# A hybrid decoder step: convolution sums and branch products in PSUM banks, sample taps as products over chunks, layer norm inside branch XA

**Profile.** One profiled execution on the slowest core, in us unless ns is written; L12 is line 12 of the kernel. 1 busy time (PEld: TensorE's weight loads), 2 busy tenths in 40 slices (PEclk: granted clock), 3 DMA queues, 4 the chain that ended last, 5 costly groups with the idle time before them and its releaser, 6 DMA issues. The chain is left out here.

```text
span 3039.2 us, 60028 instructions
## 1 busy us (share of the span) xinstructions
PE 2704.8 (89%) x19546; PEld 2649.1 (87%) x19546; DVE 1926.3 (63%) x3651; ACT 1380.6 (45%) x2673; POOL 2237.4 (74%) x1819
## 2 busy tenths in 40 slices
PE   7778889999878999999987777899998789999997
PEld 6778879999867999999887777799997689999997
DVE  5699952797487345333676998429966863443336
ACT  4543344444423455555645433444443234455555
POOL 5676656799766878888766765568987678788886
PEclk9888989999999999999999999999999999999999
DMA  4334544445311555555443345444552125555554
GB/s 159 116 113 129 138 118 151 145 146 159 110 42 58 164 156 165 180 166 165 140 141 116 110 131 136 127 138 146 159 158 84 42 78 165 153 166 181 166 165 130
DMA packets 126240, 411.02 MB, mean 135 GB/s; under 512 B 20016, under 2 KB 24496, under 8 KB 125360
## 3 DMA queue, kind: packets, MB, share of 16 engines
q1 hardware_dynamic: 120160, 403.38, 43.3%
q10 hardware_dynamic: 5968, 6.22, 1.0%
HBM read 403.32 MB, written 6.22 MB: 135 GB/s over the span
## 5 line engine op out<-in xcount | busy, mean ns | idle before, releaser
L542 POOL TENSOR_TENSOR w_low<-raw,w_high 128x512 fp32r<-128x512 f32 x1450 | 1991.3, 1382 | 660.0 <-ACT w_high L863 584.0
L863 ACT ACTIVATE w_high<-raw 128x512 fp32r<-128x512 f32 x1266 | 796.7, 633 | 1166.0 <-PE bank L610 1158.6
L608 PE MATMUL bank<-xn_high,w_high 128*128 128x288 f32 x3456 | 1045.9, 303 | 74.8 <-POOL w_low L542 44.6
L609 PE MATMUL bank<-xn_low,w_high 128*128 128x288 f32 x3456 | 1031.8, 299 | 0.0
L610 PE MATMUL bank<-xn_high,w_low 128*128 128x288 f32 x3456 | 1027.6, 297 | 0.0
L608 PEld LDWEIGHTS bank<-xn_high,w_high 128*128 128x128 f32 x3456 | 661.2, 191 | 86.2 <-POOL w_low L542 53.9
L1512 DVE TENSOR_TENSOR c_lo<-acts,c_hi 128x288 fp32r<-128x288 f32 x352 | 380.9, 1096 | 448.0 <-ACT c_hi L1063 448.0
L610 PEld LDWEIGHTS bank<-xn_high,w_low 128*128 128x128 f32 x3456 | 662.1, 192 | 0.0
L609 PEld LDWEIGHTS bank<-xn_low,w_high 128*128 128x128 f32 x3456 | 661.7, 191 | 0.4
L608 PE MATMUL bank<-c_hi,w_high 128*128 128x288 f32 x2048 | 609.0, 297 | 10.0 <-DVE c_lo L1512 9.9
L610 PE MATMUL bank<-c_hi,w_low 128*128 128x288 f32 x2048 | 605.7, 296 | 0.0
(11 more groups left out here) (232 smaller groups left out, 2776.3 us busy)
## 6 DMA issues: line engine op xcount, KB each, us to landing
raw<-w_u SPq DMA_DIRECT2D x256, 512.0 KB, 3.5
raw<-w_v SPq DMA_DIRECT2D x256, 512.0 KB, 3.5
raw<-w_in_t SPq DMA_DIRECT2D x136, 512.0 KB, 3.5
raw<-w_q SPq DMA_DIRECT2D x32, 512.0 KB, 3.5
raw<-w_ab SPq DMA_DIRECT2D x32, 256.0 KB, 2.7
raw<-w_c SPq DMA_DIRECT2D x16, 512.0 KB, 3.6
raw<-w_out_t SPq DMA_DIRECT2D x16, 512.0 KB, 3.6
raw<-w_first SPq DMA_DIRECT2D x12, 512.0 KB, 3.6
```

The lines of the kernel that those rows point to most:

```text
L542: nc.gpsimd.tensor_tensor(w_low[slot][:, :, :], raw[s][:, 4 * half:4 * half + 4, :], w_high[slot][:, :, :].bitcast(F32), ALU.subtract)\
L608: nc.tensor.matmul(out, high, m_high, start=start, stop=False)
L609: nc.tensor.matmul(out, high, m_low, start=False, stop=False)
L863: A(w_high[2 * (s % 2) + half][:, :, :], raw[s][:, 4 * half:4 * half + 4, :], ACT.Copy)\
```

**Old kernel.**

| what | value |
|---|---|
| time, median of 3 runs | 3039.2 us (3033.11 to 3041.23) |
| the profiled execution: its own time, and its span | 3041.36 us, 3039.2 us |
| PE, busy share of the span | 2704.8 us, 89% |
| POOL (GpSimd) | 2237.4 us, 74% |
| DVE (VectorE) | 1926.3 us, 63% |
| ACT (ScalarE) | 1380.6 us, 45% |
| TensorE clock granted, mean | 0.959 |

**Task.**

```python
u  = rmsnorm(x) @ w_in              # columns for A, B, C, D and four gates
ya = b_gate * conv3(c_gate * xv)
yb = pool(u_b) @ w_grp * scale
xconv = conv4(xc) + b_conv          # RG-LRU: r, ig from xconv by head
h  = scan(a * h + sqrt(1 - a**2) * ig * xconv);  yc = h * gelu(yg)
c  = conv31(val * sigmoid(gate)) + b_conv;  yd = silu(layernorm(c))
m  = g0 * (ya @ w_pa) + g1 * (yb @ w_pb) + g2 * (yc @ w_pc) + g3 * (yd @ w_pd)
x += m @ w_out
x += peer(rmsnorm(x))
```

**Patch.** The running sums of the convolutions of C, D and A move from SBUF into halves of PSUM banks; the last tap writes the result to SBUF. The sample columns are no longer convolved tap by tap: for each output column one multiplication over all chunks, samples and taps, and one reduction over the taps. Branch products XC and XA are formed in PSUM banks, gates have a buffer of their own instead of sharing that of yg, and the last sums (DP) stay in PSUM with the high part copied by ScalarE. C's convolution stands ahead of the softplus chain, its split goes out in four parts, and one reciprocal of the recurrence is replaced by a product. A's convolution is divided among the merges of XB; the remaining taps of D go in pairs into the merges of XC, and the layer norm's sums and square stand inside XA. The diff, cut to its core and with its indentation shortened:

```diff
-p_b, y_a, prod = over("p_b", "p_b", CA), over("y_a", "y_a", CA), over("prod", "prod", 4)
+p_b, y_a = over("p_b", "p_b", CA), over("y_a", "y_a", CA)
 y_b = over("y_b", "p_b", CA)
 wins = [place(f"win{i}", offs["d_gate"] + i * 512, [row("b")])[:, :] for i in range(2)]
-gates = over("gates", "yg", KC)
+prod_flat = place("prod_flat", offs["prod"], [4 * T])[:, :]
+yb_flat = place("yb_flat", offs["yb_high"], [CA * T])[:, :]
+gates = place("gates", NKEYS * T, [KC, T])[:, :, :]
...
-        pe.wait_ge(pooled if s == 0 else c_conv, 1)
+        if s == 0:
+            pe.wait_ge(pooled, 1)
+            pe.wait_ge(c_conv, 1)
         high, low = pair[src]
         for k0, wh, wl, count in halves("S", 0, s):
             k0 += 4 * (s == 3)
             for k in range(4):
+                if s > 0 and k % 2 == 0:
+                    pe.wait_ge(c_conv, (k0 + k) // 2 + 1)
...
+    def branch_pairs(name, src, g):
+        turn = BRANCHES[name][1]
+        for s in range(0, RING, 2):
+            pe.wait_ge(evacuated, 2 * g + (EVAC[name] + s // 2 - 1))
+            tile(name, g, s, res[s], "x", evac=False)
+            pe.wait_ge(y_ready, turn + 1)
+            pe.wait_ge(gates_free, 2 * g + (KC * turn + s // 2 + 1))
+            tile(name, g, s + 1, res[5 + s], src, evac=False)
...
-    branch("XA", "a")
+    branch_pairs("XA", "a", 0)
+    pe.wait_ge(d_conv, 1)
+    ln_sum(cd, ln_sum1)
+    with pe.Fori(1, 3) as g:
+        branch_pairs("XA", "a", g)
+    pe.wait_ge(ln_squared, 1)
+    ln_sum(d_gate, ln_sum2)
+    branch_pairs("XA", "a", 3)
...
-        if s == LN_TILES[0]:
-            pe.wait_ge(d_conv, 1)
-            for k in range(CA):
-                last = nc.tensor.matmul(res[4], ones[:, :], cd[:, k, :], start=(k == 0), stop=(k == CA - 1))
-            last.then_inc(ln_sum1, 1)
+        if s == 1:
+            pe.wait_ge(merges_done, 1)
...
+    for g in range(2):
+        branch_group("XA", g)
+    act.wait_ge(ln_centred, 1)
+    A(d_gate, cd, ACT.Square).then_inc(ln_squared, 1)
+    branch_group("XA", 2)
+    branch_group("XA", 3, WIDTH["DG"][:2])
...
+    def merged_high(c):
+        act.wait_ge(chunk_summed, c + 1)
+        A(m_high[:, c, :], bank[4 + c % RING][:, 0:T], ACT.Copy).then_inc(chunk_high, 1)
+    m_high = pair["merged"][0]
+    for g in range(2):
+        for s in range(RING):
+            ahead("DP", g, s, WIDTH["DP"][:2] if g == 0 else (8, 8))
+            if 4 * g + s > 0:
+                merged_high(4 * g + s - 1)
+    merged_high(KC - 1)
...
+    def conv_tap(m, sums, out, bias):
         e, n = ext[m], CHUNKS[m]
         col = PCOL["conv_" + m]
-        def tap(j):
+        def tap(j, last=False):
             for c in range(n):
                 w = par[:, bass.ds(j * n + (col + c), 1)]
                 pr = e[:, c, bass.ds(j, TP)]
-                sa = w4[:, :, bass.ds(j, TS)]
+                if isinstance(j, int) and j == 0:
                     b = pcol(bias, c) if bias else 0.0
-                    did(V.tensor_scalar(o_p, pr, w, b, ALU.mult, ALU.add))
-                    did(V.tensor_scalar(o_s, sa, w, b, ALU.mult, ALU.add))
+                    did(V.tensor_scalar(sums[c], pr, w, b, ALU.mult, ALU.add))
                 else:
-                    did(V.scalar_tensor_tensor(o_p, pr, w, o_p, ALU.mult, ALU.add))
-                    did(V.scalar_tensor_tensor(o_s, sa, w, o_s, ALU.mult, ALU.add))
+                    did(V.scalar_tensor_tensor(out[:, c, 0:TP] if last else sums[c], pr, w, sums[c],
+                                               ALU.mult, ALU.add))
         return tap
+    def conv_samples(m, out, bias, scratch, spot):
+        n, taps = CHUNKS[m], CONV[m]
+        e = ext[m][:, :, PAD[m] + TP:row(m)].rearrange("p c (b w) -> p c b w", b=NB)
+        col = PCOL["conv_" + m]
+        w, b = spot[:, 0:taps * n], spot[:, taps * n:taps * n + n]
+        did(V.tensor_copy(w, par[:, col:col + taps * n]))
+        if bias:
+            did(V.tensor_copy(b, pcol(bias, 0, n)))
+        settle()
+        w = w.rearrange("p (j c) -> p c j", c=n).unsqueeze(2).to_broadcast([P, n, NB, taps])
+        size = n * NB * taps
+        sets = max(1, min(TS, 1152 // size))
+        product = [scratch[:, i * size:(i + 1) * size].rearrange("p (c b j) -> p c b j", c=n, b=NB)
+                   for i in range(sets)]
+        s_out = by_seq_all(out)
+        for t0 in range(0, TS, sets):
+            for t in range(t0, t0 + sets):
+                did(V.tensor_tensor(product[t - t0], e[:, :, :, t:t + taps], w, ALU.mult))
             settle()
+            for t in range(t0, t0 + sets):
+                did(V.tensor_reduce(s_out[:, :, :, t], product[t - t0], AX.X, ALU.add))
+            settle()
+        if bias:
+            for t in range(TS):
+                did(V.tensor_tensor(s_out[:, :, :, t], s_out[:, :, :, t],
+                                    b.unsqueeze(2).to_broadcast([P, n, NB]), ALU.add))
+            settle()
...
+    dve.wait_ge(evacuated, EVAC["C"] + 8)
+    c_tap = conv_tap("c", [bank[4 + c // 2][:, c % 2 * TP:(c % 2 + 1) * TP] for c in range(CC)], xconv,
+                     "conv_c_b")
+    for j in range(CONV["c"]):
+        c_tap(j, j == CONV["c"] - 1)
+        settle()
+    conv_samples("c", xconv, "conv_c_b", yb_flat, bank[4])
+    xc_high, xc_low = pair["xconv"]
+    for c in range(0, CC + 2, 2):
+        if c < CC:
+            did(V.tensor_copy(xc_high[:, c:c + 2, :], xconv[:, c:c + 2, :]))
+        if c > 0:
+            dve.wait_ge(v_step, steps.n - (c < CC))
+            V.tensor_tensor(xc_low[:, c - 2:c, :], xconv[:, c - 2:c, :],
+                            xc_high[:, c - 2:c, :].bitcast(F32), ALU.subtract).then_inc(c_conv, 1)
...
-    conv("c", xconv, "conv_c_b")
-    split(xconv, "xconv", c_conv)
...
-    did(V.tensor_scalar(xconv, rg, 0.5, 0.5, ALU.mult, ALU.add))
-    settle()
-    did(V.reciprocal(xconv, xconv))
-    settle()
-    V.tensor_tensor(rg, rg, xconv, ALU.mult).then_inc(lru_ratio, 1)
+    did(V.tensor_tensor(xconv, aa, aa, ALU.mult))
+    settle()
+    V.scalar_tensor_tensor(rg, xconv, 1.0, rg, ALU.add, ALU.mult).then_inc(lru_ratio, 1)
...
-    d_tap = conv_tap("d", cd, "conv_d_b")
+    conv_samples("d", cd, "conv_d_b", prod_flat, bank[4])
+    d_tap = conv_tap("d", [bank[4 + c // 2 * 2][:, c % 2 * TP:(c % 2 + 1) * TP] for c in range(CA)], cd,
+                     "conv_d_b")
...
-    steps.loop(early, d_more, 2 * CA)
-    def merge(name, g, s, after):
+    steps.loop(early, d_more, CA)
+    def merge(name, g, s, taps):
         turn = BRANCHES[name][1]
         c = 2 * g + s // 2
         dve.wait_ge(half_done, 2 * number(name, g, s) + 2)
         dve.wait_ge(evacuated, 2 * g + (EVAC[name] + s // 2 + 1))
-        out = acc[:, c, :] if turn == 0 else prod[:, s, :]
+        out = acc[:, c, :] if turn == 0 else bank[s][:, 0:T]
         V.tensor_tensor(out, bank[4 + s][:, 0:T], gates[:, c, :], ALU.mult).then_inc(gates_free, 1)
+        for j in taps:
+            settle()
+            d_tap(j, isinstance(j, int) and j == CONV["d"] - 1)
         if turn > 0:
             dve.wait_ge(gates_free, c + (KC * turn + 3))
-            did(V.tensor_tensor(acc[:, c, :], acc[:, c, :], prod[:, s, :], ALU.add))
-        d_tap(c + (after + 1))
-    def merges(name):
-        def body(g):
-            for s in (1, 3):
-                merge(name, g, s, early + KC * turn)
-        steps.loop(GROUPS[name], body, 2 * (2 * CA + (turn > 0)))
-    merges("XB")
+            did(V.tensor_tensor(acc[:, c, :], acc[:, c, :], bank[s][:, 0:T], ALU.add))
+            if not taps:
+                settle()
     dve.wait_ge(evacuated, EVAC["A"] + 12)
+    a_sums = [bank[1 + c // 2 * 2][:, c % 2 * TP:(c % 2 + 1) * TP] for c in range(CA)]
+    a_tap = conv_tap("a", a_sums, y_a, None)
     gb, gc, xv = ua[:, 0:CA, :], ua[:, CA:2 * CA, :], ua[:, 2 * CA:3 * CA, :]
-    conv("a", y_a, None)
-    did(V.tensor_tensor(y_a, y_a, gb, ALU.mult))
-    split(y_a, "a", y_ready)
-    merges("XC")
-    merges("XA")
+    def a_part(c):
+        if c == 0:
+            did(V.tensor_tensor(prompt_of(ext["a"], "a"), gc[:, :, 0:TP], xv[:, :, 0:TP], ALU.mult))
+            did(V.tensor_tensor(samples_of(ext["a"], "a"), by_seq_all(gc), by_seq_all(xv), ALU.mult))
+            settle()
+        elif c == 1:
+            conv_samples("a", y_a, None, prod_flat, bank[1])
+        elif c < 5:
+            a_tap(c - 2)
+            settle()
+        elif c == 5:
+            for i in range(2):
+                did(V.tensor_tensor(y_a[:, 2 * i:2 * i + 2, 0:TP],
+                                    bank[1 + 2 * i][:, :].rearrange("p (c t) -> p c t", c=2),
+                                    gb[:, 2 * i:2 * i + 2, 0:TP], ALU.mult))
+            did(V.tensor_tensor(by_seq_all(y_a), by_seq_all(y_a), by_seq_all(gb), ALU.mult))
+            settle()
+        elif c == 6:
+            split(y_a, "a", y_ready)
+    for c in range(KC):
+        merge("XB", c // 2, 2 * (c % 2) + 1, [early + 1 + c])
+        a_part(c)
```

(158 more changed lines are left out.)

**Estimate beforehand.** VectorE was taken as the resource behind TensorE's stops in each layer's mixer. Per layer 15, 26, 7 and about 8 us make 56 us, twice, 112 us off 3039.2: 2927 us, range 2880 to 2985 us.

**Effect.** Run time went down by 4.5%.

| what | before | after |
|---|---|---|
| time, median | 3036.15 us (3033.03 to 3041.23, 4 runs) | 2900.22 us (2890.83 to 2902.04, 4 runs) |
| ratio, 95% interval | | 0.9547 [0.9524, 0.957] |
| profiled execution: own time, span | 3041.36, 3039.2 us | 2899.97, 2898.1 us |
| PE busy | 2704.8 us | 2670.1 us |
| POOL busy | 2237.4 us | 2233.1 us |

The kernel is 135.9 us faster. Between the two profiled spans, 141.1 us apart, TensorE's idle time falls by 106.4 us (from 3039.2 - 2704.8 = 334.4 to 2898.1 - 2670.1 = 228.0 us) and its busy time by 34.7 us, for the same 19546 matmuls, at a granted clock of 0.980 against 0.959 in the mean. VectorE lost 288.4 us of busy time, GpSimd 4.3 us.

A forecast was written before the change was run, and what follows sets the result against it.

The forecast's parts named there:

- The mechanism of the place: VectorE's taps in the mixer: slow through contention that an operand in a PSUM bank avoids; 805 ns a prompt tap of D.
- The prices: VectorE's convolution of D: prompt taps about 0.45 us each in PSUM, sample taps as eight operations and a bias about 12 us.
- The sum by stops: Mixer, per layer: 15 us at C, 26 at the branches, 7 at the layer norm, about 8 more; 56 us.
- TensorE's stop for C's convolution: Second layer's mixer, low part of the convolution of C: 15 of 17.1 us expected back, no longer waiting behind the softplus.
- The stop for the layer norm's sums: Second layer's mixer: 7 of 8.1 us expected back, with the layer norm running under XA.
- The branch products: Second layer's mixer, stops of 13.1, 14.8 and 8.7 us, mostly for banks VectorE has yet to merge: 26 of 36.6 us back.
- The last term: Per layer, about 8 us from GpSimd being less disturbed and TensorE's clock not dropping after stops.
- the five stops: TensorE's stops ending on VectorE in the second layer's mixer: C's convolution, three at branch products, layer norm sums; 61.8 us.
- 43 us of VectorE's time for the place: Prompt taps of D with sums in PSUM: 96.6 - 54 = 43 us saved on VectorE.
- 55 us for the samples: D's 120 sample taps, 67.8 us on VectorE, become eight operations and a bias, about 12 us, saving 55 us.
- the order counts: Mixer: A's convolution spread between merges, C's no longer behind the softplus, layer norm under XA; no separate size given.
- way to slower: Taps in PSUM still 0.8 us; eight XB merges with parts of A's convolution hold PE 4 us longer each; about 3060 us; slower 0.04.

**Why the prediction came out as it did.**

The forecast was 2927 us, 112 us less; 135.9 us came. The main cause is the one that it named: VectorE's convolutions held TensorE up in the mixer. With the sums put back into SBUF and the samples convolved tap by tap again, and all else as in the changed kernel, the time was 3032.53 us, 0.9981 of that before, and TensorE's stops at the branch products were back at 36.5 us a layer, from 36.6 before and 0.0 after the change; these two parts carry 132 of the 136 us.

**The mechanism of the place: right.** The forecast read the slow taps in SBUF as contention that an operand in a bank avoids. The trace of the kernel before points to it already. Two windows of 10 us (columns: window, length, busy time and count of PE, PEld, DVE, ACT, POOL, then clock, DMA share, GB/s), and VectorE's timeline in each (start, duration):

```profile
1690.00:1700.00 10.00, 7.82 (x45) 7.12 (x44) 9.93 (x5) 3.12 (x6) 10.00 (x4) 0.83 0.22 75
1720.00:1730.00 10.00, 2.02 (x8) 2.03 (x9) 9.50 (x34) 0.00 (x0) 0.00 (x0) 0.54 0.17 53
```

```profile
1698.08 1.48 DVE L1142 SCALAR_TENSOR_TENSOR cd<-ext_d,par,cd 128x256 f32<-128x256 f32 x1
1699.48 1.28 DVE L1143 SCALAR_TENSOR_TENSOR cd<-ext_d,par,cd 128x32 f32<-128x32 f32 x1
...
1723.20 0.48 DVE L1142 SCALAR_TENSOR_TENSOR cd<-ext_d,par,cd 128x256 f32<-128x256 f32 x1
1723.60 0.25 DVE L1143 SCALAR_TENSOR_TENSOR cd<-ext_d,par,cd 128x32 f32<-128x32 f32 x1
```

Where GpSimd works (POOL 10.00 of 10 us) a tap takes 1.48 us and a sample tap 1.28; where it stands still (0.00) they take 0.48 and 0.25. TensorE (2.02 us) and ScalarE (0.00 us) nearly stand still there too, and the DMA moves 53 GB/s against 75, so the trace alone does not say which of them it is. A run does: with the sums in SBUF and GpSimd forming only 32 of the 512 columns of each half tile's low part, the taps took 481 ns instead of 948, while TensorE was busy 60.00 of 60 us and the DMA moved 170 GB/s. With GpSimd so relieved the place of the sums costs 12 us of time instead of 84, and the rest stands at C's convolution, which still ran beside GpSimd at full work. In the changed kernel taps with their sum in a bank took 473 to 491 ns, also where GpSimd worked (busy 50.48 of the 60 us from 1640 us on).

**The prices: right.** A prompt tap was put at 0.45 us and took 0.483; the sample columns of D at 12 us, and took 4 x 1.19 + 4 x 1.19 us and 0.6 us for the bias, 10.1 us.

**The sum by stops, second layer: one term too small, one right by luck.** TensorE's stop for C's convolution was to give 15 us and gave 13.9 (17.1 to 3.2). The stop for the layer norm's sums was to give 7 and gave 8.1. The branch products were to give 26 of 36.6 us and gave all of it: this is the term that was mis-sized. Two more stops that the sum left out, on the merged sums and on yd, fell from 5.5 and 3.8 us to 0.6 and 2.1, another 6.6 us. The one on the merged sums was 0.6 us with the old convolutions too, so it went with another part of the change. The last term, 8 us for GpSimd being less disturbed and for the clock, was right in its size by luck: the wait for GpSimd's low parts did not fall, it rose from 13.8 to 22.3 us. Its instructions in the mixer took 1415 ns in the mean instead of 1442. With the old convolutions back, and TensorE's stops for them, the wait was still 20.1 us, so most of the rise does not come from TensorE stopping less; what it comes from is not shown. With a higher granted clock, 0.980 against 0.959 in the mean, TensorE's busy time fell by 34.7 us over two layers, 17.4 each; the products of the layer norm's sums, for instance, took 707 ns each before, right behind the 8.1 us stop at a granted clock of 0.50, and 406 ns after at 1.00. The lines of before, TensorE, 1500 to 1960 us, that stand in no earlier group:

```profile
L608 PE MATMUL bank<-xn_high,w_high 128*128 128x288 f32 x576 | 174.8, 303 | 22.8 <-POOL w_low L542 13.8 <-DVE xn_low L369 8.9
...
L608 PE MATMUL bank<-merged_high,w_high 128*128 128x288 f32 x40 | 13.5, 338 | 5.5 <-DVE merged_low L1346 5.5
...
L608 PE MATMUL bank<-yd_high,w_high 128*128 128x288 f32 x32 | 10.9, 341 | 3.8 <-DVE yd_low L1329 2.3 <-POOL w_low L542 1.5
```

Together 13.9 + 8.1 + 36.6 + 6.6 + 17.4 - 8.5 = 74.1 us for the second layer, against 141.1 / 2 = 70.6 a layer between the profiled spans; in the first layer the five stops were smaller before, 55.7 us against 61.8.

**Why the branches gave everything.** The forecast left 10.6 of the 36.6 us standing and gave no reason. Nothing was left of them with VectorE's work for a step, 4.23 us, shorter than TensorE's step of 6.37 us. Timeline of VectorE in XC, changed kernel, and then the same kernel with its sums in SBUF:

```profile
1676.95 0.47 DVE L1337 TENSOR_TENSOR bank<-bank,gates 128x288 f32<-128x288 f32 x1 [2.13 <-PE bank L612]
1677.33 1.66 DVE L1164 SCALAR_TENSOR_TENSOR bank<-ext_d,par,bank 128x256 f32<-128x256 f32 x4
1679.16 1.67 DVE L1164 SCALAR_TENSOR_TENSOR bank<-ext_d,par,bank 128x256 f32<-128x256 f32 x4 [0.18 <-DVE bank L1164]
1680.74 0.45 DVE L1343 TENSOR_TENSOR acc<-acc,bank 128x288 f32 x1
1683.32 0.47 DVE L1337 TENSOR_TENSOR bank<-bank,gates 128x288 f32<-128x288 f32 x1 [2.14 <-PE bank L612]
```

```profile
1768.42 0.45 DVE L1338 TENSOR_TENSOR prod<-bank,gates 128x288 f32<-128x288 f32 x1
1768.78 4.42 DVE L1165 SCALAR_TENSOR_TENSOR cd<-ext_d,par,cd 128x256 f32<-128x256 f32 x4
1773.39 4.51 DVE L1165 SCALAR_TENSOR_TENSOR cd<-ext_d,par,cd 128x256 f32<-128x256 f32 x4 [0.18 <-DVE cd L1165]
1777.82 1.51 DVE L1344 TENSOR_TENSOR acc<-acc,prod 128x288 f32 x1
1779.26 0.45 DVE L1338 TENSOR_TENSOR prod<-bank,gates 128x288 f32<-128x288 f32 x1
```

In the first, a step lasts 6.37 us, VectorE's work in it 4.23 us, and VectorE waits 2.14 us for TensorE, which sets the pace; from the first to the eighth merge of XC the mean step is 6.34 us. In the second this step lasts 10.84 us, a long one, and VectorE never waits; the mean over XC is 8.29 us. With the sums in PSUM but the samples tap by tap it is 9.24 us, with sums in SBUF and samples tap by tap 9.51 us.

**Not foreseen: that the two savings do not add up in time.** The forecast set 43 us of VectorE's time for the place beside 55 us for the samples and did not ask what one brings without the other. Undone alone, the place cost 84 us and the products 97 us, undone together only 132 us. Either part undone is enough to make VectorE's mean step in XC (8.29 or 9.24 us) longer than TensorE's 6.34 us. A tap in SBUF also waits longer where fewer of them are left: 948 ns with 120 of them, 671 and 599 ns with 240. That GpSimd is busier when TensorE stops less, and that the mean rises for this reason, is argued and was not tried by itself. Nor do the runs say how much of the products' 97 us is fewer instructions and how much fewer waits: convolved tap by tap, D's samples took 75.9 us, and by estimate 120 x 0.244 = 29 us of that had no tap waited (0.244 us is the median of before), against 10.1 us as products.

**Wrong: that the order counts.** The forecast named C's convolution ahead of the softplus, A's convolution spread over the merges and the layer norm under XA among what frees TensorE. With all of that undone alone the time was 2898.65 us, the same as with it, and the stops for C's convolution and the layer norm stayed at 3.1 and 0.0 us: the shorter convolutions end them without the new order. With the old convolutions, the order and all the other parts together brought 0.2%; the order alone was not timed there, nor any of the other parts alone. The forecast's way to slower, taps in PSUM at 0.8 us as before, did not occur: they took 0.483 us.

**What to carry to other kernels.**

When an engine feeds the bottleneck step by step, compare its time for one step with the bottleneck's. Here VectorE's 4.23 us of work in a step of 6.37 us left none of the 36.6 us of stops at the branch products, and with its mean step at 8.29 or 9.24 us, longer than TensorE's 6.34 us, one of the two remedies alone returned 47 or 35 us of the 132 us that both gave. Look at the spread of one instruction, not only at its mean: the taps with a minimum and median of 0.47 and 0.48 us and a maximum of 1.6 us were waiting for another engine, and relieving GpSimd in a trial showed which (948 to 481 ns in the mean). Here an operand moved into PSUM cost no more (a median of 483 ns against 479) and ended the wait (a mean of 483 ns against 805). Before spending effort on reordering an engine's queue, shorten its work, and see whether the order still matters.

**What the runs showed that was not expected.**

The wait costs a tap of 32 elements about as much as one of 256. One line's durations, minimum/median/maximum in ns, for the prompt taps and sample taps before, and for the prompt taps after:

```profile
L1142 DVE SCALAR_TENSOR_TENSOR cd<-ext_d,par,cd x240: 468/479/1597, 192.0 to 1889.0; 128x256 f32<-128x256 f32 x120
L1143 DVE SCALAR_TENSOR_TENSOR cd<-ext_d,par,cd x240: 235/244/1365, 193.4 to 1889.4; 128x32 f32<-128x32 f32 x120
```

```profile
L1164 DVE SCALAR_TENSOR_TENSOR bank<-ext_d,par,bank x232: 473/483/491, 178.5 to 1716.5; 128x256 f32<-128x256 f32 x116
```

The longest wait is 1.13 us for 256 elements and 1.13 us for 32, a little less than one GpSimd instruction (median 1.29 us). The mean waits over D's 120 taps are alike too: 805 - 479 = 326 ns and 565 - 244 = 321 ns. So the small taps in SBUF pay most for their size, and the tap with its sum in a bank, 473 to 491 ns, is no slower than an undisturbed one in SBUF.

GpSimd's instructions too are longer beside some of VectorE's: 2.45 us in the mean in one stretch, 1.27 us in another. GpSimd's timeline before, around the reciprocal (1649.69 to 1664.24 us; 14.55 us) and around the scan with its neighbours (start, duration, count):

```profile
1645.31 14.29 POOL L542 TENSOR_TENSOR w_low<-raw,w_high 128x512 fp32r<-128x512 f32 x9 [1.34 <-ACT w_high L863]
...
1673.71 27.00 POOL L542 TENSOR_TENSOR w_low<-raw,w_high 128x512 fp32r<-128x512 f32 x11 [0.88 <-ACT w_high L863]
```

Nine of its instructions take 14.29 us, and the last five of them, which lie wholly beside the reciprocal with its one input, 6.34 us, 1.27 us each. But eleven take 27.00 us, 2.45 us each, mostly beside products and a scan with two inputs in SBUF. The scan lasts 5.76 us from 1681.71 on, and the longest GpSimd instruction 5.91 us from 1682.61 on. That it waits for the scan is read from this overlap; no run takes the scan away or changes the number of inputs. The scan and its neighbours are still there in the changed kernel: it lasts 5.76 us from 1599.28 on, and two GpSimd instructions take 7.16 us from 1598.93 on.
